# Gate and up products of a feed-forward layer: two column tiles of a weight panel interleaved, matmul by matmul, in two PSUM banks

## The edit

For each panel the loop over the k tiles is now outside, and inside it the three products are issued for both column tiles, one after the other: consecutive matmuls go to the two banks of the panel in turn. Both banks are waited for before the first matmul. Each tile still increments the semaphore of finished tiles at its last matmul. In the first turn of a layer the sum of squares follows both tiles.

```diff
                 def turn(i, first):
                     for s in range(2):
                         w = split_ready(q0 + s, i=i * 2)
-                        for m in range(2):
-                            if not first:
-
-                                pe.wait_ge((gate_scaled, hid_raw)[s], i * 2 + (base + m - 1))
-                            elif h == 1:
-
-                                pe.wait_ge(x_added, KD * ADDITIONS.index(f"down{n}0") + 2 * s + m + 1)
-                            fresh = norm_tile(3 + 2 * n) if first and h == 0 and s == 0 and m == 0 else None
-                            split_job(2 * s + m, w, m * P, h2_parts, each=fresh).then_inc(gemm_done, 1)
+                        if not first:
+
+                            pe.wait_ge((gate_scaled, hid_raw)[s], i * 2 + base)
+                        elif h == 1:
+
+                            pe.wait_ge(x_added, KD * ADDITIONS.index(f"down{n}0") + 2 * s + 2)
+                        fresh = first and h == 0 and s == 0
+                        for k in range(KD):
                             if fresh:
-                                statistics(f"ffn{n}")
+                                norm_tile(3 + 2 * n)(k)
+                            for weight, moving in ((0, 0), (0, 1), (1, 0)):
+                                for m in range(2):
+                                    last = mm(psum[:, (2 * s + m) * BANK:(2 * s + m + 1) * BANK], w[weight][:, k, m * P:(m + 1) * P],
+                                              h2_parts[moving][:, k, :], start=(k, weight, moving) == (0, 0, 0), stop=k == KD - 1 and weight == 1)
+                                    if k == KD - 1 and weight == 1:
+                                        last.then_inc(gemm_done, 1)
+                        if fresh:
+                            statistics(f"ffn{n}")
```

## The computation

```python
FFN_HIDDEN = ((8 * D_MODEL + 3 * 256 - 1) // (3 * 256)) * 256      # 2816

def rms_norm(x, g):
    xf = x.astype(F32)
    y = xf * lax.rsqrt(jnp.mean(xf * xf, axis=-1, keepdims=True) + NORM_EPS)
    return (y * g.astype(F32)).astype(x.dtype)

def swiglu(x, wg, wu, wd):
    return (jax.nn.silu(x @ wg) * (x @ wu)) @ wd

def second_block(...):
    ...
        h = h + mix
        h = h + swiglu(rms_norm(h, norm_ffn[i]), ffn_gate[i], ffn_up[i], ffn_down[i])
    return rms_norm(h, norm_final)
```

## Baseline

| | |
|---|---|
| time, median of 3 runs | 2891.28 us (2889.09 to 2895.96) |
| span of the profiled execution | 2890.9 us |
| TensorE matmuls (PE) | 2805.8 us busy, 97%, 14588 |
| weight loads (PEld) | 2174.3 us, 75%, 14588 |
| VectorE (DVE) | 1363.5 us, 47% |
| GpSimd (POOL) | 1351.7 us, 47% |
| ScalarE (ACT) | 863.6 us, 30% |
| chain that ended last | PE 83%, DVE 11%, ACT 2%, issue 2%, POOL 1% |
| matmuls of the shared helper, lines 944 to 946 | 3464 each; 390, 365 and 365 ns mean |

### One profiled run, no edit

One profiled execution on the slowest core, in us unless ns is written; L12 is line 12 of the kernel. 1 busy time (PEld: TensorE's weight loads), 2 busy tenths in 40 slices (PEclk: granted clock), 3 DMA queues, 4 the chain that ended last, 5 costly groups with the idle time before them and its releaser, 6 DMA issues.

```text
span 2890.9 us, 36778 instructions
## 1 busy us (share of the span) xinstructions
PE 2805.8 (97%) x14588; PEld 2174.3 (75%) x14588; DVE 1363.5 (47%) x2234; ACT 863.6 (30%) x1607; POOL 1351.7 (47%) x1106
## 2 busy tenths in 40 slices
PE   7999999999999999999999999999999998999997
PEld 5888777777878877677786666788787755788886
DVE  3320556676563122434847566523724956511113
ACT  3011332331131134321326345232233234322222
POOL 2334322334443654458765544844545313644443
PEclk8999999999999999999999999999999999999999
DMA  7112222223421222123321112232323321423322
GB/s 263 52 45 66 64 69 95 66 70 99 132 76 52 66 73 67 61 73 123 117 74 59 59 54 78 77 102 84 101 87 93 122 57 34 127 87 91 99 85 75
DMA packets 244837, 243.81 MB, mean 84 GB/s; under 512 B 5392, under 2 KB 234640, under 8 KB 244048
## 3 DMA queue, kind: packets, MB, share of 16 engines
q1 hardware_dynamic: 243376, 237.96, 25.9%
q0 software_dynamic: 1312, 3.80, 0.5%
HBM read 233.22 MB, written 7.34 MB: 83 GB/s over the span
## 4 chain that ended last, share of the span: by engine, by line
PE 83%; DVE 11%; ACT 2%; issue 2%; POOL 1%; SPq 1%; DMA 0%; DVEq 0%; POOLq 0%; ACTq 0%
PE psum L944 22%; PE psum L946 21%; PE psum L945 21%; PE psum L1214 4%; PE psum L1193 1%; PE psum L1149 1%; DVE columns L2658 1%; PE psum L1169 1%; PE psum L1482 1%; PE psum L1148 1%; PE psum L1331 1%; POOL columns L3383 1%; PE psum L1218 1%; PE psum L1502 1%; SPq L781 1%
## 5 line engine op out<-in xcount | busy, mean ns | idle before, releaser
L944 PE MATMUL psum<-columns,columns 128*128 128x512 f32 (+1 forms) x3464 | 1350.4, 390 | 13.5 <-POOL columns L3383 5.1
L946 PE MATMUL psum<-columns,columns 128*128 128x512 f32 (+1 forms) x3464 | 1264.4, 365 | 0.0
L945 PE MATMUL psum<-columns,columns 128*128 128x512 f32 (+1 forms) x3464 | 1262.7, 365 | 0.0
L3383 POOL TENSOR_TENSOR columns<-columns,columns 128x512 fp32r<-128x512 f32 (+1 forms) x676 | 907.1, 1372 | 437.4 <-ACT columns L1876 404.1
L3379 POOL TENSOR_TENSOR columns<-columns,columns 128x512 fp32r<-128x512 f32 x392 | 420.2, 1102 | 994.1 <-PE psum L946 768.8
L944 PEld LDWEIGHTS psum<-columns,columns 128*128 128x128 f32 x3464 | 655.3, 189 | 198.3 <-issue 77.0
L945 PEld LDWEIGHTS psum<-columns,columns 128*128 128x128 f32 x3464 | 655.8, 189 | 125.7 <-issue 29.4
L946 PEld LDWEIGHTS psum<-columns,columns 128*128 128x128 f32 x3464 | 654.2, 189 | 111.8
L1876 ACT ACTIVATE columns<-columns 128x1024 fp32r<-128x1024 f32 (+2 forms) x154 | 136.8, 936 | 171.9 <-PE psum L946 166.2
L2658 DVE SCALAR_TENSOR_TENSOR columns<-columns,columns,columns 128x256 f32<-128x256 f32 x224 | 155.8, 749 | 0.0
L2640 DVE SCALAR_TENSOR_TENSOR columns<-columns,psum 128x512 f32<-128x512 f32 x80 | 54.8, 685 | 184.9 <-PE psum L1214 182.5
(11 more groups left out here) (414 smaller groups left out, 2730.5 us busy)
## 6 DMA issues: line engine op xcount, KB each, us to landing
columns<-in_w_merge SPq DMA_DIRECT2D x32, 1024.0 KB, 6.6
columns<-in_w_ada SPq DMA_DIRECT2D x24, 1024.0 KB, 5.8
columns<-in_w_in SPq DMA_DIRECT2D x22, 1024.0 KB, 5.3
columns<-in_ev_w_in SPq DMA_DIRECT2D x22, 1024.0 KB, 5.3
columns<-in_ffn_gate SPq DMA_DIRECT2D x22, 1024.0 KB, 5.3
columns<-in_ffn_up SPq DMA_DIRECT2D x22, 1024.0 KB, 5.3
columns<-in_ffn_down SPq DMA_DIRECT2D x16, 768.0 KB, 4.6
columns<-in_ffn_down SPq DMA_DIRECT2D x16, 640.0 KB, 4.2
```

Of the source, the lines that this page charges most:

```text
L944: mm(dst, weights(0, k), moving(0, k), start=start and k == 0, stop=False)
L945: mm(dst, weights(0, k), moving(1, k), start=False, stop=False)
L946: last = mm(dst, weights(1, k), moving(0, k), start=False, stop=stop and k == k_tiles - 1)
L3383: last = g.tensor_tensor(low[:, c], raw[:, c], high[:, c].bitcast(F32), ALU.subtract)
```

## Measured

About level: a run takes 0.27% more time than it did.

The changed kernel takes 2900.9 us (median of 12 runs, 2894.95 to 2905.61) beside 2892.8 us of the kernel before: the ratio is 1.0027, with a 95% interval of 1.0020 to 1.0035, or 6 to 10 us more. The two profiled executions differ by 10.7 us; of these, 8.6 us arise in two places, the first turn of each of the two layers (the start of the same matmul in both traces, some way ahead of the place and just behind it, moves apart by 4.4 and by 4.2 us). The rest, 2.1 us, is the sum of differences of either sign, up to some 2 us each, along the whole span; most lie in stages that the change does not touch.

What follows compares the result with a forecast made beforehand. It took TensorE, busy for 97% of the span, to bound the kernel. Matmul rate and middle turns unchanged, the late chain in two layers adds 4.7 us: 2891.3 + 4.7 = 2896; predicted 2895 us, range 2882 to 2903.

Steps and rivals of the forecast that it cites:

- no difference over 0.2% as the likeliest case: Whole kernel: time stays within 0.2% of the kernel before; chance 0.50.
- slower next: Whole kernel: slower by more than 0.2%; chance 0.33.
- The loss that it had worked out, 4.7 us: First turn of both layers: the next gate panel's split ends about 2.3 us late in each, on the path setting the end.
- The banks: Gate and up products: changing bank at every matmul leaves the 2,112 matmuls at 0.232 us each, about 490 us.
- The way to a faster kernel that it named: Gate and up matmuls: accumulating into the bank just written costs; alternating gives back 15 ns each, 32 us; chance of faster 0.17.
- The turns in the middle: Most turns: paired evictions queue, the next panel's split comes about 0.7 us later, with some 2.9 us to spare; nothing lost.
- The late chain: Each layer's first turn: sum after 48 matmuls, not 24; chain moves about 5.1 us, split ends about 2.3 us late.
- a wait of some 0.5 us that goes: Each layer's first turn: the wait before the sum disappears, taking some 0.5 us off the 5.6 us shift.

## Review

### Why the prediction was right, and what it left out

The prediction was 2895 us in a range of 2882 to 2903 us, with no difference over 0.2% as the likeliest case and slower next. The kernel takes 2900.9 us, 0.27% more than before: inside the range, in its upper part, and just in the second of these cases. The loss that it had worked out, 4.7 us, is a little over half of the measured 8 us; that the range held the rest, which no term of the sum named, is luck.

**The main cause.** The sum of squares of a layer's first turn is issued after 48 matmuls instead of 24. From it hang the reciprocal norm, the scaling of the gate tiles, their SiLU, the high part of the next gate panel on ScalarE, which stands behind the SiLU in its program, and the low part on GpSimd: 14 us from the sum to the finished panel. That chain had 2.9 us to spare, and now TensorE waits 3.2 us for the panel, once in each of two layers. With the sum put back to its old place, and the tiles still interleaved, the kernel took 2893.0 us beside 2893.5 us (ratio 0.9994); with the old order of tiles and only the sum moved it took 2901.8 us (ratio 1.0026). With the tiles interleaved and the sum another 24 matmuls later, the wait was 9.1 us and the time 2918.1 us (ratio 1.0076). The interleaving has no part in the loss that these runs can tell.

**The banks.** The prediction said that going to another PSUM bank at every matmul would leave their rate as it was. That was right: 96 undisturbed matmuls took 22.31 us before and 22.32 us after, 0.232 us each. Its rows showed only that one change of bank costs nothing; that staying in a bank costs nothing either, the changed kernel showed. The way to a faster kernel that it named, 15 ns given back on each matmul, does not exist here. The Trainium skill ("TensorE: Matmul & The Clock Gate", "Wait — 56ns, not 53.3ns?") gives 215.7 ns from start to start of back-to-back matmuls of 512 columns at full clock, and names no data type; these fp32r products stand 232 ns apart in either order, so the figure does not hold here, and the excess is not the price of staying in a bank. The Trainium skill ("TensorE: Matmul & The Clock Gate", "A second HAM failure mode: psum-queue depth-cycling") tells of a kernel that went through banks in turn and stood idle between its groups of matmuls so often that the clock oscillated; here, with the sum in its old place, the interleaved products had no such idle time and ran at a granted clock of 1.00, with 23 or 24 matmuls in every 5 us looked at.

**The turns in the middle.** The prediction said that the later evictions would fit into the slack of the split panels. That was right: in the gate and up stage no new wait appears outside the first turns. A split that ended 2.9 us ahead of its panel's use now ends 2.3 us ahead.

**The late chain.** The prediction moved the whole chain by 5.1 us, 24 matmuls less a wait of some 0.5 us that goes, and had the panel come 2.3 us late in each layer, 4.7 us in all. The mechanism is the measured one, and the size is near: TensorE waits 3.2 us, and in the one layer where the clock did not fall with this wait (of the kernel with only the sum moved), 2.7 us were lost.

**The term that was missing.** A wait of 3.2 us has a price beyond itself. Behind it the granted clock was 0.67 and 0.66 over 5 us in the two layers of the changed kernel's profile, so two thirds of that time at 1.2 GHz, and 16 or 17 matmuls ran where 23 fit. The layers lost 4.4 and 4.2 us there. With only the sum moved, one and the same execution had a wait of 3.2 us with the fall in the first layer and without it in the second: 4.5 and 2.7 us lost. Twice 2.7 us is 5.4 us, and the falls bring it to 8.6 us in the profiled execution; the runs lie at 6 to 10 us. That it is the standing idle that lets the clock fall was tried by filling the wait: with matmuls that nobody needs in its place the clock stayed at 1.00 in both layers, in two such kernels; of six waits left idle in the traces of the changed kernel, of the one with only the sum moved and of the one with the sum still later, of 3.2 to 9.2 us, five had the clock fall. With the wait filled to its length the layers lost 2.9 and 2.7 us in the trace, in place of 4.4 and 4.2 us. That kernel took 2898.6 us (ratio 1.0022, 1.0013 to 1.0031): in line with the saving, but too close to the changed kernel to show it by time.

### What to carry to other kernels

Where the order of a TensorE program changes, look first at the single instructions that start a chain on other engines (a sum, a statistic, a transposition): moving one by 24 matmuls cost all that was measured here, while the order of 2,112 matmuls cost nothing that could be told. Compare the spare time of the chain with the shift: 2.9 us of slack against 5.6 us. A wait that a forecast finds on TensorE can cost more than its length when the engine stands idle, because the matmuls behind it may run at half clock for a while: here 4.2 to 4.5 us for a wait of 3.2 us, and 2.7 us where the clock stayed up.

### What the runs showed of the hardware

The clock can fall after only 3.2 us without matmuls, in a kernel that keeps TensorE busy for 97% of its span, and it does so behind some waits and not behind others: one trace has the same wait in two layers, with a granted clock of 0.67 behind the one and 1.00 behind the other. With waits of 9.1 and 9.2 us it fell in both layers, to 0.54 and 0.50 in windows of 5 us that begin 0.8 and 0.6 us behind them, and each layer lost 11.3 us. The Trainium skill ("TensorE: Matmul & The Clock Gate", "What's actually happening") says that half clock is the default and that activity releases it; the filled waits agree with that, at a granted clock of 1.00 in all four.

A plain float32 matmul of 128 by 512 appears as two records, and seven in a row took 5.6 us: 0.80 us each, about 3.5 times the 0.232 us of one in fp32r.
